# Two stages of a prefill-and-decode layer reordered: gather groups issued as a two-stage pipeline, and prompt stage A issued between the steps of stage B

## What was changed

In decode attention a group's work is split into two generators: `S1` (index copy, gathers, casts, transposes, `cT`, `rT`) and `S2` (scores, exp, values). `S1` of group n+1 and `S2` of group n are issued one step of each in turn, `S1` first. The last value matmul of a group now counts (`inc=(i == 7)`), and the end of a sequence is issued after `S1` of the next sequence's first group. In the prompt mixer `stageA` becomes a generator too, and two steps of it are issued for each one of `stageB1` and `stageB2`. The two transposes ahead of the `St` copies, and the two of `cqn`, are no longer separate steps.

```diff
-        n = 0
-        for b in range(NB):
+        def S1(b, g, gb):
+            P.op('dve', lambda: nc.vector.tensor_copy(out=six[gb][:, :], in_=idx[:, b, g:g + 1]), r=['s_idx'], w=[('s_six', gb)])
+            yield
+            P.dma('pool', lambda: nc.gpsimd.indirect_dma_start(
+                out=Gf[gb][:, :, :]...
+            yield
+            P.dma('pool', lambda: nc.gpsimd.indirect_dma_start(
+                out=GRf[gb][:, :, :]...
+            yield
+            P.op('dve', lambda: nc.vector.tensor_copy(out=G[gb][:, :, 0:128], in_=Gf[gb][:, :, :]), r=[('s_Gf', gb)], w=[('s_G', gb)])
+            yield
+            P.op('dve', lambda: nc.vector.tensor_copy(out=GR[gb][:, :, 64:96], in_=GRf[gb][:, :, :]), r=[('s_GRf', gb)], w=[('s_GR', gb)])
+            yield
+            for i in range(8):
+                P.op('pe', lambda: nc.tensor.transpose(out=p_tb[:, i, :], in_=G[gb][:, i, 0:128], identity=identb[:, :]),
...
+                yield
+            P.op('act', lambda: nc.scalar.copy(out=cT[gb][:, :, :], in_=p_tb[:, :, :]), r=[('ptb', 'ops')], w=[('s_cT', gb)])
+            yield
+            for i in range(8):
+                P.op('pe', lambda: nc.tensor.transpose(out=p_tr[0:96, i, :], in_=GR[gb][:, i, :], identity=identb[:, :]),
...
+                yield
+            P.op('dve', lambda: nc.vector.tensor_copy(out=rT[gb][64:96, :, :], in_=p_tr[64:96, :, :]), r=['s_ptr2'], w=[('s_rT', gb)])
+            yield
+
+        def S2(b, g, gb, qlt, qrt):
+            for i in range(8):
+                P.op('pe', lambda: nc.tensor.matmul(p_s[gb][:, i, :], lhsT=cT[gb][:, i, :], rhs=qlt, start=True, stop=False),
...
+                yield
+                P.op('pe', lambda: nc.tensor.matmul(p_s[gb][:, i, :], lhsT=rT[gb][64:96, i, :], rhs=qrt, start=False, stop=True),
...
+                yield
+            P.op('act', lambda: nc.scalar.activation(out=pT[gb][:, :, :], in_=p_s[gb][:, :, :], func=AF.Exp, scale=scale),
+                 r=[('s_ps', gb)], w=[('s_pT', gb)])
+            yield
+            for i in range(8):
+                P.op('pe', lambda: nc.tensor.matmul(p_ov[0:64, 0:129], lhsT=pT[gb][:, i, :], rhs=G[gb][:, i, :], start=state['first'], stop=False),
+                     r=[('s_pT', gb), ('s_G', gb)], w=['s_pov'], inc=(i == 7))
+                state['first'] = False
+                yield
+
+        groups = [(b, g) for b in range(NB) for g in range(NG)]
+        run2([S1(groups[0][0], groups[0][1], 0)])
+        for gi_, (b, g) in enumerate(groups):
+            gb = gi_ % 2
...
+            gens = [S2(b, g, gb, qlt, qrt)]
+            if gi_ + 1 < len(groups):
+                nb_, ng_ = groups[gi_ + 1]
+                gens.insert(0, S1(nb_, ng_, (gi_ + 1) % 2))
+            run2(gens)
+            if g != NG - 1:
+                continue
...
@@ stageA
+            yield        (after each load, activation and VectorE op, after the
+                          transposes with their copy, after each group of 8
+                          projection matmuls, and after each of the 8 of p_zc)
@@ stageB2
                 P.op('pe', lambda: nc.tensor.transpose(out=p_tb[:, k, :], in_=cqn[b][:, k * 128:(k + 1) * 128], identity=identb[:, :]),
                      r=[k_('cqn'), 'identb'], w=['ptb'], inc=(k == 1))
-                yield
...
-        def stageB(blk):
-            g1_, g2_ = stageB1(blk), stageB2(blk)
...
-        stageA(0)
+        def run_interleaved(gens):
+            alive = list(gens)
+            while alive:
+                for (g, steps) in list(alive):
+                    try:
+                        for _ in range(steps):
+                            next(g)
+                    except StopIteration:
+                        alive.remove((g, steps))
+
+        run_interleaved([(stageA(0), 1)])
         for blk in range(nblk):
+            gens = [(stageB1(blk), 1), (stageB2(blk), 1)]
             if blk + 1 < nblk:
-                stageA(blk + 1)
-            stageB(blk)
+                gens.insert(0, (stageA(blk + 1), 2))
+            run_interleaved(gens)
```

More of the change, by code:

```diff
@@ L915, in emit_sample_attn @@
             P.op('act', lambda: nc.scalar.copy(out=QLT[:, :, h, :], in_=p_m[:, 0:128].rearrange("p (b t) -> p b t", t=8)), r=['s_pm'], w=['s_QLT'])
-        n = 0
-        for b in range(NB):
+        state = {'first': True}
+        def S1(b, g, gb):
+            dbg = cfg.get('debug')
+            P.op('dve', lambda: nc.vector.tensor_copy(out=six[gb][:, :], in_=idx[:, b, g:g + 1]), r=['s_idx'], w=[('s_six', gb)])
+            yield
+            P.dma('pool', lambda: nc.gpsimd.indirect_dma_start(
+                out=Gf[gb][:, :, :].rearrange("p a c -> p (a c)"), out_offset=None, in_=I['ckv_cache'].rearrange("(r g) c -> r (g c)", g=8),
+                in_offset=bass.IndirectOffsetOnAxis(ap=six[gb][:, 0:1], axis=0)), r=[('s_six', gb)], w=[('s_Gf', gb)])
+            yield
+            P.dma('pool', lambda: nc.gpsimd.indirect_dma_start(
+                out=GRf[gb][:, :, :].rearrange("p a c -> p (a c)"), out_offset=None, in_=I['ckr_cache'].rearrange("(r g) c -> r (g c)", g=8),
+                in_offset=bass.IndirectOffsetOnAxis(ap=six[gb][:, 0:1], axis=0)), r=[('s_six', gb)], w=[('s_GRf', gb)])
+            yield
+            if dbg and b == 0 and g == 0:
+                P.dma('sp', lambda: nc.sync.dma_start(out=O['dbg_G'], in_=Gf[gb][:, :, :].rearrange("p a c -> p (a c)")), r=[('s_Gf', gb)], w=['dbg_G'])
+                yield
+                P.dma('sp', lambda: nc.sync.dma_start(out=O['dbg_GR'], in_=GRf[gb][:, :, :].rearrange("p a c -> p (a c)")), r=[('s_GRf', gb)], w=['dbg_GR'])
+                yield
[5 more added lines that the diff above has]
+                P.op('pe', lambda: nc.tensor.transpose(out=p_tb[:, i, :], in_=G[gb][:, i, 0:128], identity=identb[:, :]),
+                     r=[('s_G', gb), 'identb'], w=[('ptb', 'ops')], inc=(i == 7))
+                yield
[3 more added lines that the diff above has]
+                P.op('pe', lambda: nc.tensor.transpose(out=p_tr[0:96, i, :], in_=GR[gb][:, i, :], identity=identb[:, :]),
+                     r=[('s_GR', gb), 'identb'], w=['s_ptr2'], inc=(i == 7))
+                yield
+            P.op('dve', lambda: nc.vector.tensor_copy(out=rT[gb][64:96, :, :], in_=p_tr[64:96, :, :]), r=['s_ptr2'], w=[('s_rT', gb)])
+            yield
@@ new lines, in S2 @@
+        def S2(b, g, gb, qlt, qrt):
+            dbg = cfg.get('debug')
+            for i in range(8):
+                P.op('pe', lambda: nc.tensor.matmul(p_s[gb][:, i, :], lhsT=cT[gb][:, i, :], rhs=qlt, start=True, stop=False),
+                     r=[('s_cT', gb), 's_QLT'], w=[('s_ps', gb)], inc=False)
+                yield
+                P.op('pe', lambda: nc.tensor.matmul(p_s[gb][:, i, :], lhsT=rT[gb][64:96, i, :], rhs=qrt, start=False, stop=True),
+                     r=[('s_rT', gb), 's_QRT'], w=[('s_ps', gb)], inc=(i == 7))
+                yield
+            if dbg and b == 0 and g == 0:
+                P.op('dve', lambda: nc.vector.tensor_copy(out=dps[:, :], in_=p_s[gb][:, :, :].rearrange("p a c -> p (a c)")), r=[('s_ps', gb)], w=['s_dps'])
+                yield
+                P.dma('sp', lambda: nc.sync.dma_start(out=O['dbg_ps'], in_=dps[:, :]), r=['s_dps'], w=['dbg_ps'])
+                yield
+            P.op('act', lambda: nc.scalar.activation(out=pT[gb][:, :, :], in_=p_s[gb][:, :, :], func=AF.Exp, scale=scale),
+                 r=[('s_ps', gb)], w=[('s_pT', gb)])
+            yield
+            for i in range(8):
+                P.op('pe', lambda: nc.tensor.matmul(p_ov[0:64, 0:129], lhsT=pT[gb][:, i, :], rhs=G[gb][:, i, :], start=state['first'], stop=False),
+                     r=[('s_pT', gb), ('s_G', gb)], w=['s_pov'], inc=(i == 7))
+                state['first'] = False
+                yield
@@ L918, in emit_sample_attn, with run2 @@
+        def run2(gens):
+            alive = list(gens)
+            while alive:
+                for g_ in list(alive):
+                    try:
+                        next(g_)
+                    except StopIteration:
+                        alive.remove(g_)
+        groups = [(b, g) for b in range(NB) for g in range(NG)]
+        run2([S1(groups[0][0], groups[0][1], 0)])
+        for gi_, (b, g) in enumerate(groups):
+            gb = gi_ % 2
             qlt = QLT[:, b, :, :].rearrange("p h t -> p (h t)")
@@ L919, in emit_sample_attn @@
             qrt = QRT[64:96, b, :, :].rearrange("p h t -> p (h t)")
[L920 to L957, removed]
@@ L958, in emit_sample_attn @@
+            if g == 0:
+                state['first'] = True
+            gens = [S2(b, g, gb, qlt, qrt)]
[5 more added lines that the diff above has]
+                continue
             P.op('pe', lambda: nc.tensor.matmul(p_m[0:8, 0:64], lhsT=St['ckvT_s'][:, b * 8:(b + 1) * 8], rhs=qlt, start=True, stop=False),
@@ L1241, in stageB2 @@
                 yield
-        def stageB(blk):
-            g1_, g2_ = stageB1(blk), stageB2(blk)
```

(17 more changed lines are left out.)

## What the kernel has to compute

```python
def mixer(hn, pos, past_c, past_kr, h0, conv0, p):
    z = hn @ p['w_in']
    x_l, g_l, c_q, c_kv, k_r = split(z)          # 512, 512, 256, 128, 32
    xc, conv_new = causal_conv(x_l, conv0, p['conv_w'], p['conv_b'])
    hs, h_new = rg_lru(xc, h0, ...)              # sigmoid gates, scan over positions
    y_lru = jax.nn.gelu(g_l) * hs
    q = (rmsnorm(c_q, p['q_norm']) @ p['w_q_up'])
    ...
    q_lat = jnp.einsum('bshn,chn->bshc', q_nope, p['w_uk'])
    c_all = jnp.concatenate([past_c, c_kv], axis=1)   # past_c = cache[page_table]
    kr_all = jnp.concatenate([past_kr, k_r], axis=1)
    o_lat = mla_attend(q_lat, q_rope, pos, c_all, kr_all, k_pos)
```

## The kernel as it stood

| what | value |
|---|---|
| profiled execution / span | 11461.03 us / 11459.5 us |
| PE, PEld, DVE, ACT, POOL busy in the span | 53%, 32%, 21%, 27%, 8% |
| 2800 to 5500 us (prompt mixer): PE, DVE, ACT busy; granted clock | 762.69, 1048.66, 1203.29 us; 0.58 |
| 9000 to 10700 us (decode): PE, DVE, ACT busy; granted clock | 1009.97, 321.16, 296.79 us; 0.50 |
| first and last cast L934 (256 of them) start at | 8317.1 and 10755.0 us |

### One profiled run, no edit

How to read it: one execution, slowest core, us unless ns; L and a number is a source line. 1 busy time by engine, 2 the same in 40 slices (tenths; PEclk the granted TensorE clock), 3 DMA queues, 4 the chain that set the end, 5 groups by cost and what they waited for, 6 DMA issues and landing times.

```text
span 11459.5 us, 116454 instructions; the slowest of 8 cores (11329.4 to 11459.5 us)
## 1 busy us (share of the span) xinstructions
PE 6019.8 (53%) x38876; PEld 3627.5 (32%) x38876; DVE 2378.8 (21%) x5802; ACT 3112.4 (27%) x5510; POOL 860.6 (8%) x1016
## 2 busy tenths in 40 slices
PE   0599999992222222222244444444255555556587
PEld 0244434442222222222122222222144444444334
DVE  1111111112333333333300000000111111111121
ACT  1112111112444444444333333333111111111121
POOL 3100000000000000000100000000112211222100
PEclk9999778995555555555555555555655555555598
DMA  9634323332000000000000000000122222222333
GB/s 267 191 129 133 108 95 114 126 121 85 25 24 26 23 26 24 26 24 26 27 1 1 1 1 1 1 1 10 63 70 69 68 69 69 69 70 70 101 114 117
DMA packets 310943, 739.98 MB, mean 65 GB/s; under 512 B 48981, under 2 KB 140645, under 8 KB 310360
## 3 DMA queue, kind: packets, MB, share of 16 engines
q1 hardware_dynamic: 219256, 426.89, 11.9%
q0 software_dynamic: 91104, 305.65, 8.0%
HBM read 610.33 MB, written 122.09 MB: 64 GB/s over the span
## 4 chain that ended last, share of the span: by engine, by line
PE 43%; ACT 17%; DMA 13%; DVE 12%; issue 11%; SPq 3%; DVEq 1%; ACTq 1%; POOL 0%; POOLq 0%
DMA s_Gf<-ckv_cache,s_six 9%; PE f_pgffn L256 7%; PE f_puffn L260 7%; PE f_pyffn L273 7%; ACT a_pT L819 6%; PE a_ps L816 4%; PE a_pov L826 4%; PE s_ptb L937 2%; PE mp_pxl L1065 2%; PE s_ptr L941 2%; DVE mp_xc L1092 2%; DVE s_rT L943 2%; DVE s_G L934 2%; PE mp_pgl L1065 1%; SPq L181 1%
## 5 line engine op out<-in xcount | busy, mean ns | idle before, releaser
L819 ACT ACTIVATE a_pT<-a_ps 128x512 bf16<-128x512 f32 x1088 | 650.6, 598 | 1201.0 <-PE a_ps L816 1201.0
L826 PE MATMUL a_pov<-a_Vh,a_pT 128*128 128x65 bf16 x4352 | 412.1, 236 | 1073.5 <-ACT a_pT L819 889.9
L256 PE MATMUL f_pgffn<-f_xnTffn,f_wguffn 128*128 128x512 bf16 (+1 forms) x3872 | 943.1, 392 | 60.4 <-DMA f_wguffn<-ffn_WGU 32.2
L260 PE MATMUL f_puffn<-f_xnTffn,f_wguffn 128*128 128x512 bf16 (+1 forms) x3872 | 916.0, 383 | 0.0
L273 PE MATMUL f_pyffn<-f_wdallffn,f_hTffn 128*128 128x512 bf16 x3608 | 821.1, 392 | 0.0
L816 PE MATMUL a_ps<-a_qT,St_KhT 96*128 96x128 bf16 x4352 | 665.4, 307 | 64.2 <-ACT a_qT L809 64.2
L826 PEld LDWEIGHTS a_pov<-a_Vh,a_pT 128*128 128x128 bf16 x4352 | 266.8, 117 | 1331.5 <-issue 1331.5
L263 ACT ACTIVATE f_sgffn<-f_pgffn 128x512 f32<-128x512 f32 (+1 forms) x484 | 275.4, 569 | 1337.3 <-PE f_pgffn L256 1336.9
L265 DVE TENSOR_TENSOR f_hTffn<-f_sgffn,f_puffn 128x512 bf16<-128x512 f32 (+1 forms) x484 | 315.4, 652 | 1496.2 <-PE f_puffn L260 1336.7
L1150 PE MATMUL mp_pga<-identf_sb,mp_g 128*128 128x128 f32 x256 | 69.6, 427 | 968.3 <-DVE mp_g L1146 953.0
L256 PEld LDWEIGHTS f_pgffn<-f_xnTffn,f_wguffn 128*128 128x128 bf16 x3872 | 388.6, 104 | 529.9 <-issue 232.5
(11 more groups left out here) (330 smaller groups left out, 8084.5 us busy)
## 6 DMA issues: line engine op xcount, KB each, us to landing
f_wguffn<-ffn_WGU SPq DMA_DIRECT2D x484, 512.0 KB, 3.9
f_xtffn<-xp SPq DMA_DIRECT2D x16, 2048.0 KB, 10.1
X<-f_xtffn POOLq DMA_DIRECT2D x16, 2048.0 KB, 7.0
mp_x<-X SPq DMA_DIRECT2D x64, 512.0 KB, 3.3
wp_stgffn<-ffn_wg SPq DMA_DIRECT2D x44, 512.0 KB, 11.6
wp_stgffn<-ffn_wu SPq DMA_DIRECT2D x44, 512.0 KB, 12.6
wp_stgdffn<-ffn_wd SPq DMA_DIRECT2D x44, 512.0 KB, 11.8
ffn_WGU<-wp_obffn POOLq DMA_DIRECT2D x44, 512.0 KB, 8.8
```

The source lines that it names most:

```text
L256: P.op('pe', lambda k=k: nc.tensor.matmul(pg[pb][:, 0:T], lhsT=wgu[wb][:, 0, k, :], rhs=xnT[:, k, 0:T], start=(k == 0), stop=(k == 7)), r= ...
L260: P.op('pe', lambda k=k: nc.tensor.matmul(pu[pb][:, 0:T], lhsT=wgu[wb][:, 1, k, :], rhs=xnT[:, k, 0:T], start=(k == 0), stop=(k == 7)), r= ...
L819: P.op('act', lambda: nc.scalar.activation(out=pT[sb][:, :, :], in_=p_s[sb][:, :, :], func=AF.Exp, scale=scale), r=[('ps', sb)], w=[('pT', ...
L826: P.op('pe', lambda: nc.tensor.matmul(po[:, 0:65], lhsT=pT[sb][:, i, :], rhs=Vh[hb][:, kb, :], start=(kb == 0), stop=(kb == nkb - 1)), r=[ ...
```

## Expected

The prediction took decode's loop through cast, transposes, rope copy, index copy and gather as the bound, lengthened by mixed TensorE work. From 11468.7 us, plus 730 for decode, minus 170 for the prompt mixer, it forecast 12030 us, range 11780 to 12240.

## Measured

Slower: a run takes 5.3% more time than it did.

The kernel became slower. Over ten runs of each the median went from 11446.27 to 12220.07 us; the ratio is 1.053, with a 95% interval of 1.046 to 1.061. In some executions, many of those behind the second median among them, the cores of one die show a lower granted clock and take some per cent longer; the ratio leaves these out (11468.7 us times 1.0533 is about 12,080 us), and stages are compared on one core, core 0. The profiled execution took 12034.28 us, its span is 12032.7 us.

The account below looks back on a forecast made before the run.

Parts of the forecast that it names:

- both its terms: Decode attention's loss, plus 730 us, and the prompt mixer's gain, minus 170 us.
- The direction in decode: Decode's group loop: mixing on TensorE moves work once hidden under the gather behind it, so decode gets slower.
- The size in decode: Decode: group period about 12.2 us, 837 us more over 256 groups; plus 730 us after the gain at sequence ends.
- the first term: Decode, from cast to index copy: the mixed score matmuls add about 1.8 us per group.
- the second: Decode, from cast to index copy: waiting for the exp and four value matmuls adds 1.5 us per group.
- The sequence ends: Decode, 16 sequence ends: the next gather is already under way, giving back 7 us each, 110 us.
- The prompt half: Prompt mixer: gate matmuls at about 20.8 us instead of 23.55, 2.7 us for 63 blocks, minus 170 us.
- the part after them: Prompt mixer block, after the gate matmuls: this part does not change.
- The sum: Whole kernel: 11468.7 + 730 - 170, about 12030 us.
- The case for the other side: Prompt mixer: stage A wholly hidden, 14 us in 63 blocks (-880 us), ending about 11320 us; faster had chance 0.07.

## Afterwards

### Why the prediction came out right in its sum, and wrong in the size of both its terms

**What set the measured outcome.** The kernel became slower because in decode attention the next group's transposes are mixed on TensorE with this group's scores and values. The next index copy, which starts the next gather, now comes 7.93 us after the cast instead of 3.60, in each of 256 groups. This costs 1046 us; the prompt half, in which the next block's stage A runs between the steps of stage B, gives back 405 us (both on core 0, from trace to trace). With the prompt half alone the kernel took 0.964 of the time before (0.935 to 0.993).

**The direction in decode: right, and shown.** The prediction said that a group's period is a loop (cast, transposes, rope copy, index copy, gather, next cast), that score, exp and value work ran for nothing under the gather, and that mixing the steps would put it between the gathered data and the next index copy. Issuing the next group's transposes whole ahead of this group's scores, pipelining kept, brought the period back from 13.42 to 9.05 us. Issuing the gathers one group earlier, mixing kept, brought it to 7.99 us. Either link of the loop, once cut, removes the loss.

The Trainium skill, in "TensorE: Matmul & The Clock Gate", Part 2 (Step-by-step), says that TensorE may pull weight loads ahead but that the matmuls stay in program order. The trace agrees: TensorE stood idle for 5.55 us before a group's first transpose, while score matmuls with their operands ready were queued behind it.

**The size in decode: too small.** The prediction put "about 1.8 us" for the mixed score matmuls and "1.5 us" for the wait for the exp and four value matmuls, period 12.2 us. In the timeline after, the eleven mixed scores cost 2.05 us and the wait with the value matmuls 2.26 us; the period is 13.42 us, so +4.39 us a group, not 3.27. (With the rope transposes alone taken out of the mix, 2.68 us came back and 1.65 stayed; two of the eleven scores count with the first part there.) So the first term held roughly, and the second was mis-sized. From the first value matmul (4.92 us after the cast) to the last rope transpose it takes 1.78 us, because a value matmul and a rope transpose in alternation take 0.52 us a pair. At the 0.107 us from start to start that either kind shows in rows of eight, I estimate 0.75 us for the same eight. The difference, 1.03 us, is as large as what the two terms together fell short of 4.33 us. The sequence ends gave back 5.0 us each, not 7.

**The prompt half: wrong by a misread line.** The prediction took stage A's projections for eight steps of eight matmuls, which are then all issued ahead of the query projections, and so came to gates at 20.8 us, 2.7 us less per block and 170 us. In the change every matmul is a step: the gates start at 14.9 us and a block is 6.4 us shorter in the mean, 405 us over all blocks. Built with eight steps of eight, the mixer gained 198 us, 3.1 us a block, close to the 170 us predicted. But this too hides two errors: the gates started at 18.7 us, not 20.8, and the part after them took 22.1 us, not the 21.0 of before. In the change itself that part grew by 2.6 us in the block read, where the prediction had it unchanged.

**The sum.** Predicted: 730 less 170 is 560 us. Measured: 1046 less 405 is 641 us, and 26 us lie elsewhere. Two errors of 316 and 235 us, of opposite sign, left the predicted 12030 us beside a profiled 12034 us. That is luck, not precision. The base hid a third difference. The prediction started from 11468.7 us, and the profiled core before (11459.5 us) had spent 137 us more in the first FFN than core 0 (11332.4 us); on core 0 alone the loss is 666 us, and by the ratio of 1.053 about 610 us. The case for the other side, that stage A would be hidden wholly (880 us), did not come about: 405 us of it were gained.

### What to carry to other kernels

Before two generators are mixed step by step, write down the loop that sets the period and look at which of their instructions lies on it. On an engine that runs in program order, every step put ahead of an instruction of that loop is paid for, and every wait of that step too. Take the transfer out of the loop first: with the two gathers issued one group earlier, in the buffers already there, and the mixing kept, decode was 362 us shorter than before. No run has the early gathers without the mixing, so it stays open whether the mixing gains anything in decode at all. And the step size of the mix is part of the change: one matmul or eight per step was worth 405 or 198 us.

### What the runs showed of the hardware

A value matmul (weights 128 x 64) and a rope transpose (weights 128 x 96) in alternation took 0.52 us a pair, at a granted clock of 0.50 (1.2 GHz). In rows of eight either kind starts 0.107 us after the one before, 0.21 us for a pair. The 0.52 us stood in the kernel after and in the one with the earlier gathers alike (9001.19 to 9001.70 us there). Alternation in general does not cost this: two latent transposes and two score matmuls, mixed, took 0.54 us, as by their spacing in rows (0.107 us from transpose to transpose, 0.163 from score to score), and in the prompt mixer a gate matmul and two projections took 0.32 us, 0.107 us each. What makes the first pair slow was not tried.
